# SSM chunks of the owned tiles in two stages, with the prefix scan over blocks on GpSimd

### What does this kernel compute?

```python
def _s5_scan(u, h0_re, h0_im, abar_re, abar_im, bbar_re, bbar_im, c_re, c_im):
...
    def step(carry, u_blk):
        hr, hi = carry
        br = jnp.einsum('btgc,gpc->btgp', u_blk, bbar_re)
        bi = jnp.einsum('btgc,gpc->btgp', u_blk, bbar_im)
        pr, pi, sr, si = lax.associative_scan(_scan_op, (ar, ai, br, bi), axis=1)
        xr = pr * hr[:, None] - pi * hi[:, None] + sr
        xi = pr * hi[:, None] + pi * hr[:, None] + si
        y = jnp.einsum('btgp,gkp->btgk', xr, c_re32) - jnp.einsum('btgp,gkp->btgk', xi, c_im32)
        return (xr[:, -1], xi[:, -1]), y
...
    y_ssm = jax.nn.gelu(y_ssm + p['ssm_d'].astype(F32) * u32).astype(x.dtype)
```

### Which lines change?

For owned tiles `ssm_tile` is replaced by `ssm_own`. The work of a chunk is cut in two: stage 1 (B u, multiply, scan, prefix scan over blocks) and stage 2 (add the carries, multiply, C and D on TensorE, gelu). They are emitted in the order stage1(0), stage1(1), stage2(0), stage1(2), stage2(1) and so on, with G and the carries `kc` double by parity of the chunk. The copies and the `cmul_b` of the prefix scan go to GpSimd. The two additions of the carries a half go from GpSimd to VectorE, and write `ta` and `tb` in place of G. G becomes bf16; `hb` is single for both halves. The load of `ctb` moves into stage 2, still on GpSimd's queue. The halo tiles keep their code.

```diff
-        self.ssm_tile(ti, u_bf, f32, b16, own)
+        self.ssm_own(ti, u_bf, f32, b16) if own else self.ssm_tile(ti, u_bf, f32, b16, own)
...
+    def ssm_own(self, ti, u_bf, f32, b16):
+        TT = lambda o, a, b, op: (lambda e: e.tensor_tensor(out=o, in0=a, in1=b, op=op))
+        V = lambda fn, r, w: S.op("dve", fn, reads=r, writes=w)
+        PL = lambda fn, r, w: S.op("pool", fn, reads=r, writes=w)
+        T2 = 2 * T
+        btb = b16(4 * 2 * 128).rearrange("p (a r c) -> p a r c", a=4, r=2)
+        ctb = b16(2 * 4 * 128).rearrange("p (r a c) -> p r a c", r=2, a=4)
+        X = [f32(T2), f32(T2)]
+        ta, tb = f32(T2), f32(T2)
+        G = [[[b16(T2), b16(T2)] for _ in range(2)] for _ in range(2)]
+        hb = [b16(T2), b16(T2)]
+        NZ = NCH + 1
+        Z = [[f32(4 * NZ).rearrange("p (a c) -> p a c", a=4) for _ in range(2)] for _ in range(2)]
+        zt = [f32(4 * NZ).rearrange("p (a c) -> p a c", a=4) for _ in range(2)]
+        kc = [[f32(4 * NCH).rearrange("p (a c) -> p a c", a=4) for _ in range(2)] for _ in range(2)]
+        v4 = lambda a: a.rearrange("p (j c l) -> p j c l", j=2, l=TC)
+
+        def stage1(ch):
+            par = ch % 2
+            S.dma("sp", btb, self.bt_d[ch], reads=["bt_d"], writes=["btb"])
+            for bt in range(2):
+                P0 = 4 * ch + 2 * bt
+                for j in range(2):
+                    qq = 2 * bt + j
+                    for ri in range(2):
+                        bank = 4 + 2 * j + ri
+                        S.op("pe", lambda e, qq=qq, ri=ri, bank=bank, ch=ch: e.matmul(ps[:, bank, :], lhsT=btb[:, qq, ri, :], rhs=u_bf[:, ch, :], start=True, stop=True),
+                             reads=["btb", ("u", ch)], writes=[("ps", bank)])
+                        S.op("act", lambda e, ri=ri, j=j, bank=bank: e.copy(out=X[ri][:, j * T:(j + 1) * T], in_=ps[:, bank, :]),
+                             reads=[("ps", bank)], writes=[("X", ri)])
+                ivr = tab[:, 2, P0:P0 + 2, :].unsqueeze(2).to_broadcast([128, 2, NCH, TC])
+                ivi = tab[:, 3, P0:P0 + 2, :].unsqueeze(2).to_broadcast([128, 2, NCH, TC])
+                gr, gi = G[par][bt]
+                V(TT(v4(ta), v4(X[0]), ivr, ALU.mult), [("X", 0), "tab"], ["ta"])
+                V(TT(v4(tb), v4(X[1]), ivi, ALU.mult), [("X", 1), "tab"], ["tb"])
+                V(TT(ta, ta, tb, ALU.subtract), ["ta", "tb"], ["ta"])
+                V(lambda e, gr=gr: e.tensor_tensor_scan(out=gr, data0=self.scanmask[:, :], data1=ta, initial=0.0, op0=ALU.mult, op1=ALU.add),
+                  ["ta", "scanmask"], [("G", par, bt, 0)])
+                V(TT(v4(ta), v4(X[1]), ivr, ALU.mult), [("X", 1), "tab"], ["ta"])
+                V(TT(v4(tb), v4(X[0]), ivi, ALU.mult), [("X", 0), "tab"], ["tb"])
+                V(TT(ta, ta, tb, ALU.add), ["ta", "tb"], ["ta"])
+                V(lambda e, gi=gi: e.tensor_tensor_scan(out=gi, data0=self.scanmask[:, :], data1=ta, initial=0.0, op0=ALU.mult, op1=ALU.add),
+                  ["ta", "scanmask"], [("G", par, bt, 1)])
+            Pa = slice(4 * ch, 4 * ch + 4)
+            s0 = int(math.log2(TC))
+            zr, zi = Z[0]
+            PL(lambda e, Pa=Pa: e.tensor_copy(out=zr[:, :, 0:1], in_=self.Kc[:, 0, Pa].unsqueeze(2)), ["Kc"], ["Z0"])
+            PL(lambda e, Pa=Pa: e.tensor_copy(out=zi[:, :, 0:1], in_=self.Kc[:, 1, Pa].unsqueeze(2)), ["Kc"], ["Z0"])
+            for bt in range(2):
+                for ri in range(2):
+                    ge = G[par][bt][ri].rearrange("p (j c l) -> p j c l", j=2, l=TC)[:, :, :, TC - 1]
+                    PL(lambda e, bt=bt, ri=ri, ge=ge: e.tensor_copy(out=zt[ri][:, 2 * bt:2 * bt + 2, 1:NZ], in_=ge), [("G", par, bt, ri)], ["zt"])
+            self.cmul_b(zr[:, :, 1:NZ], zi[:, :, 1:NZ], zt[0][:, :, 1:NZ], zt[1][:, :, 1:NZ], s0, Pa, NZ - 1, zt, "zt", "Z0", add=None, eng="pool")
+            cur = 0
+            st = 1
+            sidx = s0
+            while st < NZ:
+                a, b = Z[cur], Z[1 - cur]
+                n = NZ - st
+                PL(lambda e, a=a, b=b, st=st: e.tensor_copy(out=b[0][:, :, 0:st], in_=a[0][:, :, 0:st]), ["Z%d" % cur], ["Z%d" % (1 - cur)])
+                PL(lambda e, a=a, b=b, st=st: e.tensor_copy(out=b[1][:, :, 0:st], in_=a[1][:, :, 0:st]), ["Z%d" % cur], ["Z%d" % (1 - cur)])
+                self.cmul_b(b[0][:, :, st:NZ], b[1][:, :, st:NZ], a[0][:, :, 0:n], a[1][:, :, 0:n], sidx, Pa, n, zt, "Z%d" % cur, "Z%d" % (1 - cur),
+                            add=(a[0][:, :, st:NZ], a[1][:, :, st:NZ]), eng="pool")
+                cur = 1 - cur
+                st *= 2
+                sidx += 1
+            zf = Z[cur]
+            ztag = "Z%d" % cur
+            for ri in range(2):
+                PL(lambda e, zf=zf, ri=ri, par=par: e.tensor_copy(out=kc[par][ri][:, :, :], in_=zf[ri][:, :, 0:NCH]), [ztag], [("kc", par)])
+                PL(lambda e, zf=zf, ri=ri, Pa=Pa: e.tensor_copy(out=self.Kc[:, ri, Pa].unsqueeze(2), in_=zf[ri][:, :, NZ - 1:NZ]), [ztag], ["Kc"])
+
+        def stage2(ch):
+            par = ch % 2
+            S.dma("pool", ctb, self.din["ssm_CT"][:, :, 4 * ch:4 * ch + 4, :], writes=["ctb"])
+            yb = 2 + ch % 2
+            i = 0
+            for bt in range(2):
+                P0 = 4 * ch + 2 * bt
+                fr = tab[:, 0, P0:P0 + 2, :].unsqueeze(2).to_broadcast([128, 2, NCH, TC])
+                fi = tab[:, 1, P0:P0 + 2, :].unsqueeze(2).to_broadcast([128, 2, NCH, TC])
+                gr, gi = G[par][bt]
+                kr = kc[par][0][:, 2 * bt:2 * bt + 2, :].unsqueeze(3).to_broadcast([128, 2, NCH, TC])
+                ki = kc[par][1][:, 2 * bt:2 * bt + 2, :].unsqueeze(3).to_broadcast([128, 2, NCH, TC])
+                V(TT(v4(ta), v4(gr), kr, ALU.add), [("G", par, bt, 0), ("kc", par)], ["ta"])
+                V(TT(v4(tb), v4(gi), ki, ALU.add), [("G", par, bt, 1), ("kc", par)], ["tb"])
+                V(TT(v4(X[0]), v4(ta), fr, ALU.mult), ["ta", "tab"], [("X", 0)])
+                V(TT(v4(X[1]), v4(tb), fi, ALU.mult), ["tb", "tab"], [("X", 1)])
+                V(TT(hb[0], X[0], X[1], ALU.subtract), [("X", 0), ("X", 1)], [("hb", 0)])
+                V(TT(v4(X[0]), v4(tb), fr, ALU.mult), ["tb", "tab"], [("X", 0)])
+                V(TT(v4(X[1]), v4(ta), fi, ALU.mult), ["ta", "tab"], [("X", 1)])
+                V(lambda e: e.scalar_tensor_tensor(out=hb[1], in0=X[0], scalar=-1.0, in1=X[1], op0=ALU.mult, op1=ALU.subtract),
+                  [("X", 0), ("X", 1)], [("hb", 1)])
+                for j in range(2):
+                    qq = 2 * bt + j
+                    for ri in range(2):
+                        S.op("pe", lambda e, qq=qq, ri=ri, yb=yb, i=i, j=j: e.matmul(ps[:, yb, :], lhsT=ctb[:, ri, qq, :], rhs=hb[ri][:, j * T:(j + 1) * T],
+                                                                               start=(i == 0), stop=False),
+                             reads=["ctb", ("hb", ri)], writes=[("ps", yb)])
+                        i += 1
+            S.op("pe", lambda e, yb=yb, ch=ch: e.matmul(ps[:, yb, :], lhsT=self.diagD[:, ch, :], rhs=u_bf[:, ch, :], start=False, stop=True),
+                 reads=["diagD", ("u", ch)], writes=[("ps", yb)])
+            self.gelu_evict(yb, ysm[:, ch, :], ("ysm", ch), ta[:, 0:T], tb[:, 0:T])
+
+        for step in range(9):
+            if step < 8:
+                stage1(step)
+            if step >= 1:
+                stage2(step - 1)
...
-    def cmul_b(self, orr, oi, ar, ai, sidx, Pa, n, zt, tin, tout, add=None, ztg="zt"):
+    def cmul_b(self, orr, oi, ar, ai, sidx, Pa, n, zt, tin, tout, add=None, ztg="zt", eng="dve"):
...
-        S.op("dve", TT(x0, ar, mr, ALU.mult), [tin, "apw"], [ztg])
...
+        S.op(eng, TT(x0, ar, mr, ALU.mult), [tin, "apw"], [ztg])
...
```

More of the change, by code:

```diff
@@ L1117, in ssm_tile @@
             self.gelu_evict(yb, ysm[:, ch, :], ("ysm", ch), ta[:, 0:T], tb[:, 0:T])
+    def ssm_own(self, ti, u_bf, f32, b16):
+        S = self.S
+        ps = self.ps
+        tab = self.tab
+        TT = lambda o, a, b, op: (lambda e: e.tensor_tensor(out=o, in0=a, in1=b, op=op))
+        V = lambda fn, r, w: S.op("dve", fn, reads=r, writes=w)
+        PL = lambda fn, r, w: S.op("pool", fn, reads=r, writes=w)
+        ysm = self.ysm
+        T2 = 2 * T
[100 more added lines that the diff above has]
+                stage2(step - 1)
@@ L1134, in cmul_b @@
         if add is None:
[L1135 to L1140, removed]
-            return
-        S.op("dve", TT(x0, ar, mr, ALU.mult), [tin, "apw"], [ztg])
[L1143 to L1149, removed]
+            S.op(eng, TT(orr, ar, mr, ALU.mult), [tin, "apw"], [tout])
+            S.op(eng, TT(oi, ai, mi, ALU.mult), [tin, "apw"], [tout])
+            S.op(eng, TT(orr, orr, oi, ALU.subtract), [tout], [tout])
+            S.op(eng, TT(oi, ar, mi, ALU.mult), [tin, "apw"], [tout])
+            S.op(eng, TT(ar, ai, mr, ALU.mult), [tin, "apw"], [tin])
+            S.op(eng, TT(oi, oi, ar, ALU.add), [tout, tin], [tout])
+            return
```

(8 more changed lines are left out.)

### Where does the old version spend its time?

The page is one execution under the profiler, slowest core; times in us unless marked ns, Lnnn a source line. Parts: engine busy times, 40 slices in busy tenths (PEclk is TensorE's granted clock), DMA queues, the critical chain, the costliest instruction groups (busy, mean ns, idle before and its releaser), DMA issues.

```text
span 7993.9 us, 57854 instructions; the slowest of 8 cores (7940.2 to 7993.9 us)
## 1 busy us (share of the span) xinstructions
PE 3243.0 (41%) x14432; PEld 1363.3 (17%) x14432; DVE 4232.9 (53%) x7361; ACT 1057.3 (13%) x1996; POOL 796.3 (10%) x1030
## 2 busy tenths in 40 slices
PE   6364253443108301387511287611177831048021
PEld 2121011111003100232200133200033310023011
DVE  3456666575872588621588731378831258852010
ACT  1111111111101100111200111110021110011000
POOL 2010000000001011011011011011101101101011
PEclk9686576776558655598755588755577865559555
DMA  6241240330016100176200066400046510027958
GB/s 107 50 78 29 45 71 15 74 54 16 7 24 108 34 6 8 18 120 118 60 8 7 3 111 122 73 15 8 4 70 117 96 35 8 6 33 114 167 111 143
DMA packets 169621, 457.83 MB, mean 57 GB/s; under 512 B 21248, under 2 KB 34560, under 8 KB 165648
## 3 DMA queue, kind: packets, MB, share of 16 engines
q0 software_dynamic: 130112, 366.07, 28.0%
q1 hardware_dynamic: 39184, 88.06, 4.1%
HBM read 794.64 MB, written 45.27 MB: 105 GB/s over the span
## 4 chain that ended last, share of the span: by engine, by line
DVE 44%; PE 27%; DMA 14%; issue 10%; ACT 4%; DVEq 1%; SPq 0%; ACTq 0%; POOL 0%; POOLq 0%
DVE scr L1019 11%; DVE scr L1130 8%; PE ps L650 6%; PE ps L594 6%; PE ps L590 5%; DVE scr L792 5%; DMA wD<-wd 4%; PE ps L967 3%; PE ps L610 2%; DVE rstd_s L671 2%; DMA wA<-wu 2%; DVE scr L1054 2%; DVE scr L1059 2%; DVE scr L823 2%; DVE scr L828 2%
## 5 line engine op out<-in xcount | busy, mean ns | idle before, releaser
L1111 PE MATMUL ps<-scr 128*128 128x512 bf16 x256 | 129.5, 608 | 1950.1 <-DVE scr L1019 1744.3
L1019 DVE TENSOR_TENSOR scr<-scr,tab_s 128x1024 f32<-128x1024 f32 x512 | 711.5, 1431 | 94.0 <-ACT scr L1046 71.7
L610 PE MATMUL ps<-scr,wD 128*128 128x512 bf16 (+1 forms) x2464 | 533.8, 359 | 273.8 <-DMA wD<-wd 172.3
L600 DVE TENSOR_TENSOR scr<-scr,ps 128x512 bf16<-128x512 f32 (+1 forms) x308 | 187.7, 612 | 850.9 <-PE ps L594 819.4
L590 PE MATMUL ps<-hT_s,wA 128*128 128x512 bf16 (+1 forms) x2464 | 569.6, 366 | 135.9 <-DVE hT_s L571 76.7
L594 PE MATMUL ps<-hT_s,wA 128*128 128x512 bf16 (+1 forms) x2464 | 558.1, 369 | 122.1 <-DVE scr L600 65.6
L967 PE MATMUL ps<-wKV,hT_s 128*32 128x512 bf16 (+1 forms) x1344 | 374.2, 446 | 287.2 <-DMA wKV<-w_kv 96.2
L1019 POOL TENSOR_TENSOR scr<-scr 128x1024 f32<-128x1024 f32 x128 | 303.5, 2395 | 1482.7 <-DVE scr L1130 1482.7
L650 PE MATMUL ps<-hT_s,wA 128*128 128x512 bf16 (+1 forms) x1696 | 411.0, 395 | 96.5 <-DVE hT_s L571 47.3
L1130 DVE TENSOR_TENSOR scr<-scr,apw_s 128x64 f32<-128x64 f32 (+4 forms) x1536 | 317.2, 206 | 132.2 <-DVE scr L1130 7.4
L1111 PEld LDWEIGHTS ps<-scr 128*128 128x128 bf16 x256 | 24.9, 115 | 2041.4 <-issue 2041.4
(11 more groups left out here) (201 smaller groups left out, 4849.0 us busy)
## 6 DMA issues: line engine op xcount, KB each, us to landing
wA<-wg POOLq DMA_DIRECT2D x154, 512.0 KB, 6.6
wA<-wu POOLq DMA_DIRECT2D x154, 512.0 KB, 7.8
wD<-wd POOLq DMA_DIRECT2D x308, 256.0 KB, 4.7
wKV<-w_kv POOLq DMA_DIRECT2D x21, 1024.0 KB, 9.7
wA<-w_u POOLq DMA_DIRECT2D x36, 512.0 KB, 10.1
scr<-bt_scr SPq DMA_DIRECT2D x72, 256.0 KB, 2.6
xT_s<-xT SPq DMA_DIRECT2D x8, 2048.0 KB, 20.1
skv<-c SPq DMA_DIRECT2D x32, 512.0 KB, 30.6
```

The lines of the kernel that those rows point to most:

```text
L600: S.op("dve", lambda e, pb=pb, sbi=sbi, hc=hc: e.tensor_tensor(out=hid[:, hc, :Tn], in0=sg[sbi][:, :Tn], in1=ps[:, pb + 1, :Tn], op=ALU.mult),
L610: S.op("pe", lambda e, b=b, j=j, o=o, hc=hc: e.matmul(ps[:, dbase + o, :Tn], lhsT=self.wD[b][:, j, o * 128:(o + 1) * 128], rhs=hid[:, hc, ...
L1019: TT = lambda o, a, b, op: (lambda e: e.tensor_tensor(out=o, in0=a, in1=b, op=op))
```

### How fast was the old version?

| | |
|---|---|
| time, median of 2 runs | 7979.54 us (7977.71 to 7981.36) |
| the profiled execution: its own time, span of its slowest core | 7995.63 us, 7993.9 us |
| spans of the 8 cores | 7940.2 to 7993.9 us |
| busy in the span: PE, DVE, ACT, POOL | 41%, 53%, 13%, 10% |
| share of DVE, PE, DMA in the chain that ended last | 44%, 27%, 14% |
| share of line 1019 and of line 1130 (DVE) in that chain | 11%, 8% |

### What happened to the run time?

New time over old: 1.0113, so slower.

| | before | after |
|---|---|---|
| time, median | 8001.87 us (7977.71 to 8085.77, 10 runs) | 8116.13 us (8082.62 to 8268.56, 11 runs) |
| ratio to before | | 1.0113, 95% interval 1.0071 to 1.0156 |
| span of the slowest core in the profiled execution | 7993.9 us | 8087.2 us |
| busy: DVE, POOL | 53%, 10% | 47%, 18% |
| SSM stage of an owned tile, start of the first X copy to start of the last eviction, four tiles | 568.9, 569.1, 568.8, 569.8 us | 598.1, 598.1, 597.2, 599.4 us |

Some executions ran in a slower state of the chip; the ratio leaves them out, the medians don't. The change made the kernel slower, by 1.1%: clear of the noise, but small. An owned tile's SSM stage grew by 29.0 us on average, 116 us over the four tiles.

What follows compares the result with a forecast made beforehand. VectorE set the pace before; now most of the scan stays on the path through the queued ctb load. Chunk 83 us; tile 131 plus six steps of 83 plus 29, 658 us, 92 more; four tiles 370 more: 8350 us, range 8140 to 8570.

Steps and rivals of the forecast that it cites:

- The mechanism: Stage 2: VectorE stops after 12 of 16 operations, needing hb from TensorE, whose ctb load queues behind the next chunk's prefix scan.
- the band of 2%: Whole kernel: predicted outcome of a time within 2% of the kernel before, chance 0.13; slower had 0.80.
- the sum for a chunk: Owned tile's SSM stage: one chunk's terms add up to 83 us, against 70.7 us before.
- stage 1 24.4: First stage of a chunk on VectorE: two halves of 12.2 us each, 24.4 us.
- twelve operations of stage 2 with blocking: VectorE in stage 2: 19 us, with small GpSimd operations each costing VectorE some 0.25 us.
- rest of the scan: GpSimd prefix scan: the other 54 small operations, estimated at 0.37 us each with wait, 20 us a chunk.
- load 6: Load of ctb on GpSimd's queue behind the scan: about 6 us a chunk.
- TensorE 2: TensorE between the ctb load and VectorE's last four operations of stage 2: 2 us a chunk.
- four operations: VectorE's last four operations of stage 2, after TensorE gives hb back: 5 us a chunk.
- The collision of full-size operations: Kernel before: beside GpSimd additions two VectorE operations took 5.71 us where two others took 2.36; read as engines blocking each other.
- The ends of a tile: Owned tile's SSM stage: about 131 us for the first two steps and 29 us for the last.
- The strongest rival: Small GpSimd operations at 0.3 us hardly blocked, scan 20 us, load 4, chunk 63, 7800 us in all; chance of faster 0.07.

### Why the direction was right and the size too large

The change took the prefix scan over blocks (64 small operations a chunk by the trace, 66 in the new kernel) off VectorE, where it had cost 18.0 us a chunk, and the kernel still became slower, 8116 us against 8002. The main cause is the order in GpSimd's queue. The load of the C weights (`ctb`) for chunk n is issued there behind the prefix scan of chunk n+1, and that scan can't end before stage 1 of n+1 has ended. TensorE waits for the load, VectorE for TensorE: 24.4 us idle a chunk, 683 us over the kernel. With this load alone issued ahead of the scan the kernel took 7625 us, 5.2% less than before, and the stall was gone.

Point by point:

- **The mechanism** was as forecast: VectorE does 12 of the 16 operations of stage 2, then needs `hb` (its result, which TensorE multiplies by C) back from TensorE, which needs the load, which is behind the scan. The trace shows exactly this chain, and moving the load broke it.
- **The size** was wrong: 8350 us was forecast, with a range from 8140 to 8570, and 8116 was measured. The loss of 1.1% also lies within the band of 2% to which the prediction gave a chance of 0.13. The failed step is the sum for a chunk, 83 us where 75.7 were measured (before: 70.7). Its terms, with the measured ones in brackets: stage 1 24.4 (24.9); twelve operations of stage 2 with blocking 19 (14.8); rest of the scan 20 (18.8); load 6 (4.1); TensorE 2 (1.5); four operations 5 (5.1); gelu 6.4 (6.5).
- **The largest of these errors, 4.2 of 7.4 us, is the term of the twelve operations.** GpSimd's small operations were charged to VectorE at 0.25 us each, 3 us, on top of what is left of the 19, 16 us for the twelve themselves. With GpSimd's scan beside them the twelve took 14.8 us, and with the scan back on VectorE 14.3: the blocking cost VectorE 0.5 us, and the twelve had been taken 1.7 us too dear by themselves. GpSimd pays nearly the whole price. The collision of full-size operations, which had been seen in the kernel before (two VectorE operations in 5.71 us against 2.36), was carried over to short ones.
- **The load** was priced by the median of another transfer, the weights `wA` of 512 KB (6.6 us). The load of `ctb` is 256 KB, and its own row in the trace of the kernel before gives 3.8 us; it took 4.1 us here, on a DMA share of 0.08 in that stretch:

```profile
scr<-ssm_CT POOLq DMA_DIRECT2D x40, 256.0 KB, 3.8
```

- **The rest of the scan** was counted as 54 operations. Five of the 66 had run before stage 1 ended and 13 beside stage 2, so 48 were left, and the load was issued 18.8 us after VectorE stopped.
- **The ends of a tile** were 11 us and 5 us too dear (the first two steps 120 us, 131 forecast; the last step 24, 29 forecast); for 131 and 29 no terms were given, so which of them was too large stays open. The steady steps were 7.4 us too dear, six to a tile. Together 60 us a tile (658 forecast, 598 measured), 240 us for four tiles. Without that error the forecast would have been 8110.
- **The strongest rival** was that small GpSimd operations hardly get blocked and the load takes 4 us, so that the kernel becomes faster. The load did take 4.1 us, but the small operations were blocked, one to each large VectorE operation. With the load issued early this blocking left a wait of 5.48 us a chunk and a period of 57.1 us, and the kernel was faster all the same. So with the load early the blocking costs less than a quarter of the 24.4 us, and the load's place decides.
- **The other parts** cost nothing as a whole: with the scan put back on VectorE, and everything else as changed, the kernel took 7943 us, 1.1% less than before. With the scan on GpSimd but the chunks one after the other it took 8090 us, with 22.9 us of idle VectorE a chunk; so the overlap, as ordered in the change, hid nothing that it didn't give back.
- **Not tried:** `hb` double by half. VectorE could then do its last four operations of stage 2 before TensorE has read the first half, so an estimate from their 5.1 us is that at most that much of the 24.4 us would go. Nor was the load tried on another engine's queue.

The Trainium skill's page "SBUF — State Buffer", section "Who interferes with whom", says that a VectorE instruction with two inputs in SBUF contends with a GpSimd instruction that reads SBUF. Its section "SBUF: two separate sides" says that the one that starts first has the shared ports for the whole instruction and that the other is fully blocked. The traces agree for GpSimd: a copy of 4 elements a partition took 1.07 us beside VectorE and 0.19 us alone, and one of 32 elements took 2.20 us beside a scan of 2.29 us and 0.21 us alone. For VectorE they show little of it where GpSimd's operations are short: 2.40 to 2.55 us for two operations against 2.36.

### What carries over to other kernels?

When work is moved to an engine that also issues loads, go through that engine's queue in program order, and ask of every load what now stands in front of it and what that waits for. A software pipeline overlaps only what no in-order queue ties together again; here one line's place was worth 6%. Price an engine's small operations twice, alone (0.37 us a step here) and beside the busy neighbour (1.0 to 1.3 us), and count how many large operations of the neighbour there are to slip between. Price a load by its own row in the trace, if it has one.

### What did the runs show of the hardware?

- GpSimd's `tensor_tensor` of 128x64 f32 took 0.32 us alone, with a step of about 0.44 us to the next dependent one (about 0.35 us for 128x4), and 1.12 us beside a busy VectorE. With VectorE idle, 61 operations of the scan took 22.9 us on GpSimd; on VectorE 64 took 18.0 us in the kernel before, and 66 took 18.5 us with the scan put back.
- The slowdown is one-sided for short GpSimd operations: the mean of VectorE's multiplications by the table was 1253 ns with GpSimd's scan beside part of them, and 1222 ns with the scan on VectorE.
- It isn't one-sided for long ones. In the kernel before, with GpSimd's additions of 1024 elements a partition running, a VectorE copy of 4 elements took 1.71 us, where the copy of the same size before it took 0.17 us:

```profile
4155.41 0.17 DVE L1086 COPY Kcarry<-scr 128x4 f32<-128x4 f32 x1
...
4155.68 1.71 DVE L1087 COPY Kcarry<-scr 128x4 f32<-128x4 f32 x1
```

- GpSimd slips in one short operation for each VectorE operation, also beside a scan of 2.29 us. With the load early, sixteen small operations took GpSimd 19.2 us beside the sixteen operations of stage 2; at 0.37 us a step they would take some 6 us with VectorE idle (an estimate).
